# Two fused model blocks on one core: expert rows only for filled slots, the down product in two parts, the row copy on ScalarE, and routing taken into the output product

## The chip, the core and the metric

The kernel runs on one core of a Trainium2 chip. The metric is the device time of one execution in microseconds. All data are float32. Engines are named as in the profile: PE (TensorE), DVE (VectorE), ACT (ScalarE), POOL (GpSimd) and SP (SyncE, which here only issues loads).

## The reference

The input is 512 tokens of width 1024 and 256 context tokens. A first block (modulated norms, a two-branch scan mixer, a gated feed-forward) runs once; the change does not touch it, apart from a fill that was issued beside its scan. A second block runs for two layers, each with its own weights:

```python
for l in range(2):
    mix = token_mixer(x)                  # four branches, gates, then merged @ w_o[l]
    x = layernorm(alpha * x + mix)
    x = layernorm(alpha * x + hier_moe(x))

def hier_moe(x):                          # 512 tokens, 32 experts in 4 groups of 8
    g  = top1(softmax(x @ w_rg + b_rg))   # group
    e  = top2 within the group            # so 1024 assignments of a token to an expert
    w  = group prob * normalised top-2 probs
    for each assignment: y = (silu(x @ w_gate[e]) * (x @ w_up[e])) @ w_down[e]
    return sum over the two assignments of w * y
```

w_gate and w_up are 1024 x 256 for each expert, w_down is 256 x 1024.

## The kernel before

Each engine has its own instruction stream, written out by hand, and semaphores between them; there is no scheduler. A rendezvous of four engines stands between the stages. SP loads all large weights in 2 MB chunks into a ring of four slots (`load`, L222): a chunk is loaded when PE has counted its slot free (`chunk_free`), and whoever reads it waits with `landed`. A float32 product is done in one of two ways. `mm` multiplies full float32 operands, which PE executes as two instructions a product. `mm3` (L175) takes each operand as a high part rounded to the short float32 type and a low remainder, and does three passes: high x high, high x low, low x high. The parts of a weight chunk are made by ACT (a converting copy to the high part) and DVE (chunk minus high part, written in place); for the projections that is `split_hi` and `split_lo`, in units of a quarter chunk.

The gate stage (`gate_pe`, `gate_act`, `gate_dve`) ends in the output product merged @ w_o in two column halves of 512: for each half the four row tiles of 128 tokens are accumulated in turn over the four quarter chunks (L1897 to L1911). DVE adds each finished tile to the residual and takes its statistics. After a rendezvous the routing (`route_*`) normalises the four tiles, turns each on PE, multiplies it with the router weights (tokens as the stationary operand, 36 columns), and then picks group and experts on DVE; PE counts with triangular and all-one matrices how many earlier assignments each expert has (its rank), DVE places each assignment into a slot, and one more PE product makes a table of 80 slots by 44 blocks (32 experts and 12 overflow blocks) with the token of each slot. Empty slots hold token 0, and their rows are computed like the others. The overflow blocks run only if an expert has more than 80 assignments; in the profiled execution it has not.

The experts stage is a loop over pairs of experts. For expert b, PE does `up(b)` (24 passes of gate and up in two halves), turns the rows of expert b+1 (`turn_x`), does `down(b-1)`, and turns the hidden rows of b (`turn_h`):

```python
def body(b, c, n, it):        # PE
    up(b, c, n)
    turn_x(1 - c, n + 1, it)
    down(b - 1, 1 - c, n - 1, it)
    turn_h(b, c)
```

ACT makes the high half of the next expert's weights (`w_hi`, twice), the silu, the high part of the rows, the copy of the turned hidden rows, and issues the store of 80 result rows to `y_rows` in DRAM. DVE makes the low parts (`w_lo`, twice, and `x_lo`), the product of the hidden halves, and copies the result rows of `down` from PSUM to `yb`. POOL gathers the 80 rows of an expert from `x_rows` by an indirect DMA through the token table, into one of two buffers. SP queues the loads in the order up(b+1), down(b), up(b+2), down(b+1). The down weights are used in full float32 as they land. After the last expert POOL gathers the two result rows of each token by eight indirect DMAs (`comb`), PE combines them with diagonal matrices of weights, and DVE adds the residual and normalises.

## Time and profile before

| What | Value |
|---|---|
| Time, median of 3 runs | 3342.2 us (3337.06 to 3348.68) |
| Profiled execution, its own time | 3341.87 us |
| Its span, first to last instruction | 3340.0 us |
| Busy in the span | PE 2833.9, DVE 1409.0, ACT 991.5, POOL 194.3 us |
| Mean granted TensorE clock | 0.912 of 2.4 GHz |
| Moved by DMA | 419.16 MB, mean 125 GB/s |

The span is the first block, up to about 1100 us, and two layers of the second. Busy times are sums over stages that have different limits, so they say little by themselves; the stages have to be read one by one. Matmul times of the profile overlap, so the distance from one start to the next is what a pass costs.

### The profile page before, as it was taken

The numbers are of one execution on the slowest core, as the hardware profiler recorded it, in microseconds if no ns is written. First come the engines' busy times: TensorE is split into PE (matmuls) and PEld (weight loads), VectorE is DVE, ScalarE is ACT, GpSimd is POOL, SyncE is SP. The second block draws the span as 40 slices with busy tenths as digits, with TensorE's granted clock in tenths as the row PEclk, the third lists the DMA queues.
The fourth block names the chain that finished last, engine by engine and source line by source line (L and its number), as shares of the span: only waits on it lengthen the run. The fifth ranks groups of instructions, "written<-read, shape, count | busy, mean of one in ns | idle before, by whom it ended". The sixth has DMA issues, their size and how long they took to land. (4 is left out here: it accounts for less than half of the span.)

```text
span 3340.0 us, 31022 instructions
## 1 busy us (share of the span) xinstructions
PE 2833.9 (85%) x10872; PEld 1818.9 (54%) x10872; DVE 1409.0 (42%) x2118; ACT 991.5 (30%) x1579; POOL 194.3 (6%) x202
## 2 busy tenths in 40 slices
PE   7899877579999588889986999858978999589885
PEld 1464455257777366467774444425745777444442
DVE  0104177332223256333344556523643333455554
ACT  1101222132222344332222444314343222144441
POOL 0000000000000000000001113100000000011110
PEclk9899988789999799799996999978988999599997
DMA  8301200113213202022223999920201221299994
GB/s 315 117 26 51 76 23 1 54 51 101 76 63 104 76 26 76 1 88 76 76 90 100 335 331 351 328 86 32 101 1 63 76 76 63 77 310 326 331 325 142
DMA packets 262713, 419.16 MB, mean 125 GB/s; under 512 B 17399, under 2 KB 179207, under 8 KB 262535
## 3 DMA queue, kind: packets, MB, share of 16 engines
q1 hardware_dynamic: 236448, 340.55, 30.7%
q10 hardware_dynamic: 17703, 47.76, 3.9%
q0 software_dynamic: 8448, 29.37, 3.0%
q8 instruction: 67, 1.10, 0.1%
q14 instruction: 47, 0.39, 0.0%
HBM read 390.37 MB, written 31.20 MB: 126 GB/s over the span
## 5 line engine op out<-in xcount | busy, mean ns | idle before, releaser
L179 PE MATMUL banks<-arena_parts,hT_parts 128*128 128x512 f32 x1056 | 438.8, 416 | 40.2 <-DVE ring_parts L209 28.7
L181 PE MATMUL banks<-arena_parts,ring_parts 128*128 128x512 f32 x1056 | 416.1, 394 | 0.0
L2448 DVE TENSOR_TENSOR ring_parts<-ring,hT_parts 128x2048 fp32r<-128x2048 f32 x128 | 292.5, 2286 | 289.8 <-ACT hT_parts L2364 289.8
L179 PE MATMUL banks<-hT_parts,arena_parts 128*80 128x512 f32 (+1 forms) x880 | 356.6, 405 | 43.1 <-DVE hT_parts L2445 18.6
L209 DVE TENSOR_TENSOR ring_parts<-ring,hT_parts 128x1024 fp32r<-128x1024 f32 x156 | 191.2, 1226 | 444.0 <-ACT hT_parts L205 441.2
L155 PE MATMUL banks<-ring,arena 128*80 128x512 f32 (+3 forms) x776 | 358.1, 607 | 15.8 <-DMA ring<-in_w_mod 11.6
L180 PE MATMUL banks<-ring_parts,arena_parts 128*80 128x512 f32 (+1 forms) x880 | 350.9, 399 | 0.0
L2364 ACT ACTIVATE hT_parts<-ring 128x2048 fp32r<-128x2048 f32 x128 | 244.0, 1907 | 350.4 <-DMA ring<-in_w_exp_up 332.9
L180 PE MATMUL banks<-hT_parts 128*128 128x512 f32 x864 | 338.6, 392 | 0.0
L205 ACT ACTIVATE hT_parts<-ring 128x1024 fp32r<-128x1024 f32 x156 | 165.1, 1058 | 504.1 <-PE banks L181 494.5
L155 PE MATMUL banks<-arena 128*128 128x512 f32 (+4 forms) x616 | 211.1, 484 | 62.1 <-DMA arena<-y_rows,arena 26.3
L179 PEld LDWEIGHTS banks<-arena_parts,hT_parts 128*128 128x128 f32 x1056 | 200.6, 190 | 109.5 <-issue 67.8
L155 PE MATMUL banks<-ring,hT 128*128 128x512 f32 (+3 forms) x672 | 253.9, 536 | 3.2 <-ACT hT L990 2.1
L181 PEld LDWEIGHTS banks<-arena_parts,ring_parts 128*128 128x128 f32 x1056 | 200.5, 190 | 43.9
L155 PEld LDWEIGHTS banks<-ring,arena 128*80 128x80 f32 (+2 forms) x776 | 106.6, 145 | 197.8 <-issue 178.2
L179 PEld LDWEIGHTS banks<-hT_parts,arena_parts 128*80 128x80 f32 (+1 forms) x880 | 147.7, 168 | 113.8 <-issue 56.0
L181 PE MATMUL banks<-hT_parts 128*80 128x512 f32 x512 | 204.7, 400 | 0.0
L155 PEld LDWEIGHTS banks<-ring,hT 128*128 128x128 f32 x672 | 126.7, 204 | 125.8 <-issue 122.6
L180 PEld LDWEIGHTS banks<-hT_parts 128*128 128x128 f32 x864 | 164.1, 190 | 43.5 <-issue 11.5
L155 PEld LDWEIGHTS banks<-arena 128*128 128x128 f32 (+2 forms) x616 | 108.6, 206 | 129.5 <-issue 57.1
L180 PEld LDWEIGHTS banks<-ring_parts,arena_parts 128*80 128x80 f32 (+1 forms) x880 | 147.7, 168 | 52.9 <-issue 3.0
L181 PE MATMUL banks<-hT_parts,arena_parts 128*128 128x512 f32 x368 | 145.0, 394 | 0.0
(422 smaller groups left out, 3264.4 us busy)
## 6 DMA issues: line engine op xcount, KB each, us to landing
ring<-in_w_exp_gate SPq DMA_DIRECT2D x64, 1024.0 KB, 6.7
ring<-in_w_exp_up SPq DMA_DIRECT2D x64, 1024.0 KB, 10.6
ring<-in_w_exp_down SPq DMA_DIRECT2D x128, 512.0 KB, 8.4
ring<-in_w_in SPq DMA_DIRECT2D x58, 1024.0 KB, 7.0
ring<-in_w_mod SPq DMA_DIRECT2D x24, 1024.0 KB, 8.8
y_rows<-arena ACTq DMA_DIRECT2D x64, 320.0 KB, 6.3
ring<-in_w_gate SPq DMA_DIRECT2D x11, 1024.0 KB, 5.5
ring<-in_w_up SPq DMA_DIRECT2D x11, 1024.0 KB, 8.0
```

The lines of the kernel that those rows point to most:

```text
L155: last = nc.tensor.matmul(out, l, r, start=(i == 0), stop=(i == len(pairs) - 1))
L179: nc.tensor.matmul(out, lh, rh, start=start and i == 0, stop=False)
L180: nc.tensor.matmul(out, lh, rl, start=False, stop=False)
L181: last = nc.tensor.matmul(out, ll, rh, start=False, stop=stop and i == len(terms) - 1)
L205: nc.scalar.activation(hi_unit(s[1]), unit_of(ring, n, q), ACT.Copy).then_inc(S("unit_hi"), 1)
L209: nc.vector.tensor_tensor(unit_of(ring_r, n, q), unit_of(ring, n, q), hi_unit(s[1]).bitcast(F32), ALU.subtract).then_inc(S("unit_lo"), 1)
L2364: return A_(ew_hi[:, h, :, :], half_of(ring, n, h), ACT.Copy)
L2448: return V.tensor_tensor(half_of(ring_r, n, h), half_of(ring, n, h), ew_hi[:, h, :, :].bitcast(F32), ALU.subtract)
```

## The change

It has five parts.

- Routing is taken into the output product. The second column half of w_o is done tile by tile (`wo_tile_pe`), from an own high part of the weights, and the normalisation, turning and logits of a tile come between the products of later tiles; the rendezvous between the stages is gone. The router weights are loaded earlier, from ACT's queue, after the last sigmoids. The logits are made with the router weights as the stationary operand (36 x 128), shifted by the bias on ACT and turned back. The counts are six products over several tiles at once instead of fourteen, and the placing on DVE has fewer steps, with the list of overflow blocks moved behind it.
- The slot table has -1 in empty slots, and the gathers have a bounds check that lets such an index pass. The slots of an expert are spread over the 80 partitions, rank r at partition 5 (r mod 16) + r div 16 (`slot_rank`). One slot of an empty expert points at a spare row.
- The result rows go back by an indirect DMA from POOL, filled slots alone, straight to the row of their assignment in `y_rows`, now 2 x 512 rows and a spare one. The combining reads them with eight plain loads from ACT's queue. The fill of the overflow rows is gone.
- The down product is done by `mm3`: ACT makes the high part of the down weights (`d_hi`), DVE the low part (`d_lo`) and that of the turned hidden rows (`h_lo`).
- The copy of the result rows from PSUM is ACT's (`rows`), not DVE's.

The ring is four tensors instead of one. The core of the diff:

```diff
-            for j in range(2):
-                n = N_WO + j
-                for q in range(4):
...
-                    for i in range(LT):
-                        last = mm3(ps[:, 2 * i + j, :], [(mg_hi[:, k, tok_of(i)], mg_lo[:, k, tok_of(i)], hi_cols(q, e, 0, HB), slot_lo(n)[:, k, :])
...
+        def wo_tile_pe(pe, i):
+
+            if i >= 2:
+                pe.wait_ge(S("wo_free"), i - 1)
+            for q in range(4):
+                if i == 0:
+                    pe.wait_ge(S("unit_lo"), U_GT + 36 + q + 1)
+                last = mm3(ps[:, 4 + i % 2, :], [(mg_hi[:, k, tok_of(i)], mg_lo[:, k, tok_of(i)], wo_hi[:, q, e, :], slot_lo(N_WO + 1)[:, k, :])
+                                                 for e, k in enumerate((2 * q, 2 * q + 1))], q == 0, q == 3)
+            last.then_inc(S("wo_acc"), 1)
+            if i == LT - 1:
...
+                if j == 7:
+                    route_load(act, lay)
...
-            gate_run(9, split, merged_part)
+            landed(act, N_WO + 1, R)
+            for q in range(4):
+                nc.scalar.activation(wo_hi[:, q, :, :], wo_unit(ring, q), ACT.Copy).then_inc(S("unit_hi"), 1)
...
+        def route_load(act, lay):
...
+            act.wait_ge(S("wrt_in"), 4 * 16)
             for i in range(LT):
+                act.wait_ge(S("ln1_var"), i + 1)
+                A_(stat[:, i:i + 1], mv[:, i, 1:2], ACT.Sqrt, bias=eps_b[:, :]).then_inc(S("ln1_std"), 1)
...
+                if i:
+                    shifted(i - 1)
+            shifted(LT - 1)
...
+            for i in range(LT):
+                wo_tile_pe(pe, i)
                 if i:
-                    logits(i - 1)
-            logits(LT - 1).then_inc(S("lg_acc"), 1)
+                    turn_tile(i - 1)
+                if i >= 2:
+                    logits(i - 2)
+            logits(LT - 2)
+            pe.wait_ge(S("wo_free"), LT - 1)
+            back(0)
+            back(1)
+            turn_tile(LT - 1)
+            back(2)
+            logits(LT - 1)
+            back(LT - 1).then_inc(S("lg_acc"), 1)
...
-            for i in range(LT):
-                mm(ps[:, 3, NE * i:NE * (i + 1)], [(u_lt[:, :], ohs[:, i, :])] + [(ones[:, :], ohs[:, j, :]) for j in range(i)])
-            mm(ps[:, 3, 128:160], [(ones[:, :], ohs[:, j, :]) for j in range(LT)]).then_inc(S("rank_acc"), 1)
+
+            def count(c0, c1, before, tiles, start=False, stop=False):
+                return nc.tensor.matmul(ps[:, 3, c0:c1], before[:, :], ohs[:, tiles, :].rearrange("p t n -> p (t n)"), start=start, stop=stop)
+
+            for m in range(LT):
+                count(NE * (m + 1), NE * (LT + 1), ones, slice(0, LT - m), start=(m == 0))
+            count(NE, NE * LT, u_lt, slice(1, LT))
+            count(0, NE, u_lt, slice(0, 1), stop=True).then_inc(S("rank_acc"), 1)
...
+            wo_tile_dve(dve, 0)
+            for i in range(1, LT):
+                ln_tile(dve, "ln1", i - 1)
+                wo_tile_dve(dve, i)
+            ln_tile(dve, "ln1", LT - 1)
...
-            V.tensor_scalar(over_n, cnt, CAP + 0.5, None, ALU.is_gt)
-            dr()
-            for m in range(2, (LAT - 1) // CAP + 1):
-                V.scalar_tensor_tensor(over_n, cnt, m * CAP + 0.5, over_n, ALU.is_gt, ALU.add)
-                dr()
+            V.tensor_tensor(over_t, cnt[:, None, :].to_broadcast([P, MORE, NE]), past[:, 0, :][:, :, None].to_broadcast([P, MORE, NE]), ALU.is_gt)
+            dr()
+            V.tensor_reduce(over_n, over_t.rearrange("p m e -> p e m"), AX.X, ALU.add)
+            dr()
...
-            V.tensor_copy(b_, q_)
-            dr()
-            for m in range(2, (LAT - 1) // CAP + 1):
-                V.scalar_tensor_tensor(q_, r_, m * CAP - 0.5, q_, ALU.is_gt, ALU.add)
-                dr()
...
             dve.wait_ge(S("tab_acc"), 1)
-            V.tensor_copy(tok_tab, ps[0:CAP, 6, 0:XBLK])
+            V.tensor_scalar(tab_f, ps[0:CAP, 6, 0:XBLK], -1.0, None, ALU.add)
+            dr()
+            V.tensor_scalar(tab_t, tab_f, LAT - 0.5, -float(LAT), ALU.is_gt, ALU.mult)
+            V.tensor_scalar(tab_0, tab_f[0:1, :], 0.0, 2.0 * LAT + 1.0, ALU.is_lt, ALU.mult)
+            dr()
+            V.tensor_tensor(tab_t, tab_t, tab_f, ALU.add)
+            dr()
+            V.tensor_scalar(tab_t[0:1, :], tab_t[0:1, :], 0.0, None, ALU.max)
...
         def route_pool(pool):
+            pool.wait_ge(S("chosen"), 1)
+            nc.gpsimd.iota(slot_rank, pattern=[[1, 16], [16, CAP // 16]], base=0, channel_multiplier=0, allow_small_or_imprecise_dtypes=True).then_inc(S("slots_in"), 1)
+            nc.gpsimd.memset(xg, 0.0)
+            pool.drain()
...
-            def rows_out(c, w):
+            def rows_out(c, n):
+                w = dn_rows(ring_r, n)
                 for h in range(2):
-                    last = mm(ps[0:CAP, 4 + h, :], [(e_ht[:, c, f, :], w[:, f, h * HB:(h + 1) * HB]) for f in range(2)])
+                    at = slice(h * HB, (h + 1) * HB)
+                    last = mm3(ps[0:CAP, 4 + h, :], [(ht_hi[:, c, f, :], ht_lo[:, c, f, :], dn_hi[:, f, at], w[:, f, at]) for f in range(2)], True, True)
                 return last
...
-            def down(b, c, n, it):
-                j, r = ex_down(n), R + it
-                landed(pe, j, r)
+            def down(b, c, n):
+                pe.wait_ge(S("ex_dl"), b + 1)
...
+            def down_hi(n):
+                return A_(dn_hi, dn_rows(ring, n), ACT.Copy)
+
+            def copy_rows(c):
+                return A_(yb[:, c, :].rearrange("p (a n) -> p a n", a=2), ps[0:CAP, 4:6, :], ACT.Copy)
...
+            def d_hi(b, n, it):
+                landed(act, ex_down(n), R + it)
+                down_hi(ex_down(n)).then_inc(S("ex_dh"), 1)
+
+            def rows(b, c):
+                act.wait_ge(S("ex_dn"), b + 1)
+                act.wait_ge(S("yb_free"), b + 1)
+                copy_rows(c).then_inc(S("ex_yb"), 1)
...
             def body(b, c, n, it):
+                d_hi(b - 1, n - 1, it)
                 w_hi(b + 1, n + 1, it, 0)
                 silu(b, c)
                 x_hi(b + 1, 1 - c)
                 w_hi(b + 1, n + 1, it, 1)
+                rows(b - 1, 1 - c)
                 copy_h(b, c)
-                store(b - 1, 1 - c)
 
             def last():
                 b = NE - 1
+                d_hi(b - 1, b - 1, 0)
                 silu(b, 1)
+                rows(b - 1, 0)
+                d_hi(b, b, 0)
                 copy_h(b, 1)
-                store(b - 1, 0)
-                store(b, 1)
+                rows(b, 1)
...
+            act.wait_ge(S("yb_free"), NE + 2)
+            for i in range(LT):
+                for j in range(2):
+                    act.dma_start(comb[:, i, j, :], y_rows[j * LAT + i * P:j * LAT + (i + 1) * P, :]).then_inc(S(f"comb_in{i}"), 16)
...
+            def down_lo(n):
+                return V.tensor_tensor(dn_rows(ring_r, n), dn_rows(ring, n), dn_hi.bitcast(F32), ALU.subtract)
...
             def body(b, c, n, it):
+                d_lo(b - 1, n - 1)
                 w_lo(b + 1, n + 1, 0)
                 mult(b, c)
                 x_lo(b + 1, 1 - c)
                 w_lo(b + 1, n + 1, 1)
-                rows(b - 1, 1 - c, n - 1, it)
+                h_lo(b, c)
 
             def last():
                 b = NE - 1
+                d_lo(b - 1, b - 1)
                 mult(b, 1)
-                rows(b - 1, 0, b - 1, 0)
-                rows(b, 1, b, 0)
+                d_lo(b, b)
+                h_lo(b, 1)
...
                 return g.indirect_dma_start(out=xg[:, c, :], out_offset=None, in_=x_rows,
-                                            in_offset=bass.IndirectOffsetOnAxis(ap=tok_cur[c].bitcast(U32), axis=0))
+                                            in_offset=bass.IndirectOffsetOnAxis(ap=tok_cur[c].bitcast(U32), axis=0),
+                                            bounds_check=LAT - 1, oob_is_err=False)
+
+            def put(b, c):
+                g.tensor_copy(row_cur[c], column(row_tab, b))
+                pool.drain()
+                return g.indirect_dma_start(out=y_rows, out_offset=bass.IndirectOffsetOnAxis(ap=row_cur[c].bitcast(U32), axis=0),
+                                            in_=yb[:, c, :], in_offset=None, bounds_check=2 * LAT, oob_is_err=False)
...
+            def scatter(b, c):
+                pool.wait_ge(S("ex_yb"), b + 2)
+                put(b, c).then_inc(S(f"yb_out{c}"), 16)
+
+            def stored(b, c):
+                pool.wait_ge(S(f"yb_out{c}"), 16 * ((b - c) // 2) + 16 + 8 * NE * lay if isinstance(b, int) else b * 8 + (16 - 8 * c) + lay * (8 * NE))
+                pool.sem_inc(S("yb_free"), 1)
...
+            gather(2, 0)
+            gather(3, 1)
+            gather(4, 0)
+            scatter(0, 0)
+            with pool.Fori(0, NE // 2 - 3, 1) as it:
+                for c in (1, 0):
+                    b = it * 2 + (2 - c)
+                    gather(b + 4, c)
+                    stored(b - 1, 1 - c)
+                    scatter(b, c)
...
-            pool.wait_ge(S("y_fill"), 16 * -(-OVER * CAP // LAT))
-            for c in range(2):
-                pool.wait_ge(S(f"yb_out{c}"), 16 * (NE // 2 + 1))
-            for i in range(LT):
-                for j in range(2):
-                    g.indirect_dma_start(out=comb[:, i, j, :], out_offset=None, in_=y_rows,
-                                         in_offset=bass.IndirectOffsetOnAxis(ap=row_i[:, j * LT + i:j * LT + i + 1].bitcast(U32), axis=0)).then_inc(S(f"comb_in{i}"), 16)
```

The loop over experts on ACT, the engine that gets the down weights' high part and the row copy. Before, for one expert (high weights, silu, high rows, high weights, hidden rows, store):

```order
L2364 ACTIVATE hT_parts<-ring 128x2048
L2367 ACTIVATE hT<-banks 80x256
L2376 REGISTER_ALU
L2361 ACTIVATE arena_parts<-banks 128x640
L2364 ACTIVATE hT_parts<-ring 128x2048
L2370 ACTIVATE arena<-banks 128x160
L2373 ISA
L2373 DMA y_rows<-arena 80x1024
```

And now:

```order
L2456 ACTIVATE arena_parts<-ring 128x2048
L2447 ACTIVATE hT_parts<-ring 128x2048
L2450 ACTIVATE hT<-banks 80x256
L2462 REGISTER_ALU
L2444 ACTIVATE arena_parts<-banks 128x640
L2447 ACTIVATE hT_parts<-ring 128x2048
L2459 ACTIVATE arena<-banks 80x1024
L2453 ACTIVATE arena_parts<-banks 128x160
```

The split of the down weights (L2456) stands at the head, the row copy (L2459) ahead of the hidden rows, and the store has left the queue.

The same loop on POOL, which issues the indirect DMAs. Before, one gather for each expert:

```order
L2524 ISA
L2524 COPY arena<-arena 80x1
L2526 DMA arena<-x_rows,arena 80x1024
```

And now a gather, a wait for an earlier store, and a scatter:

```order
L2637 ISA
L2637 COPY arena<-arena 80x1
L2639 DMA arena<-x_rows,arena 80x1024
L2659 ISA
L2644 ISA
L2644 COPY arena<-arena 80x1
L2646 DMA y_rows<-arena 1025x1024
```

The queue now holds two index copies and two indirect DMAs an expert, and the scatter waits for ACT's row copy.

PE in the routing of a layer. Before, after the last pass of w_o, the turning (L2051), the logits and the bias product (L155) of the four tiles:

```order
L181 MATMUL banks<-hT_parts,arena_parts 128x512
L2051 MATMUL banks<-ident,x_res 128x128 x16
L155 MATMUL banks<-arena,hT 128x36 x8
L155 MATMUL banks<-arena,ones 128x36
L2051 MATMUL banks<-ident,x_res 128x128 x8
```

And now, from the last pass of the last w_o tile on (L2094 turns a tile, L156 makes logits, L2105 turns them back):

```order
L182 MATMUL banks<-arena_parts 128x512
L2094 MATMUL banks<-ident,x_res 128x128 x8
L156 MATMUL banks<-hT,arena 36x128 x16
L2105 MATMUL banks<-ident,arena 128x36 x2
L2094 MATMUL banks<-ident,x_res 128x128 x8
L2105 MATMUL banks<-ident,arena 128x36
L156 MATMUL banks<-hT,arena 36x128 x8
L2105 MATMUL banks<-ident,arena 128x36
```

Two tiles are turned and one has its logits before that point, between the products of tiles 2 and 3; behind the last pass there remain two turnings and three tiles' logits.

## Rows read from the trace of the kernel before

**Rows 1.** Busy time, clock and DMA by stretch: w_o, routing, experts of layer 2.

```profile
core 0: us, PE busy (x) PEld busy (x) DVE busy (x) ACT busy (x) POOL busy (x), PEclk, DMA share, GB/s
2799.60:2844.60 45.00, 44.77 (x190) 36.38 (x188) 18.06 (x23) 8.72 (x9) 0.00 (x0) 0.96 0.19 64
2844.60:2907.70 63.10, 32.06 (x150) 30.59 (x149) 28.50 (x108) 6.68 (x10) 1.33 (x3) 0.53 0.28 91
2914.00:3285.60 371.60, 335.79 (x1336) 173.18 (x1336) 212.04 (x166) 153.80 (x158) 57.88 (x59) 0.98 0.94 305
```

**Rows 2.** DMA queues: packets, MB, share of sixteen engines' span (SP, ACT, POOL).

```profile
q1 hardware_dynamic: 236448, 340.55, 30.7%
q10 hardware_dynamic: 17703, 47.76, 3.9%
q0 software_dynamic: 8448, 29.37, 3.0%
```

**Rows 3.** SP's load issues (L224): count, ns, first and last start; layers 1, 2.

```profile
L224 SPq DMA_DIRECT2D ring<-in_w_exp_up x27: 532/568/990, 1832.1 to 2122.9; - x27
...
L224 SPq DMA_DIRECT2D ring<-in_w_exp_up x26: 532/532/1174, 2942.5 to 3232.2; - x26
```

**Rows 4.** Chain of waits, layer 2, one pair of experts: start, us, what.

```profile
3058.36 10.71 DMA ring<-in_w_exp_up
...
3081.08 10.76 DMA ring<-in_w_exp_up
```

**Rows 5.** Timeline, PE, one expert: start, us, engine, line, operation, tiles, shapes.

```profile
3069.40 0.77 PE L2265 MATMUL banks<-ident,arena 80*128 80x80 f32 x8 [0.30 <-issue]
...
3070.00 3.60 PE L155 MATMUL banks<-ring,arena 128*80 128x512 f32 x8
...
3074.62 0.45 PE L179 MATMUL banks<-hT_parts,arena_parts 128*80 128x512 f32 x1 [0.46 <-DVE hT_parts L2445]
...
3079.99 0.39 PE L181 MATMUL banks<-hT_parts 128*80 128x512 f32 x1
```

**Rows 6.** Groups by shape, experts of layer 2, ACT and DVE: busy us, mean ns.

```profile
L2364 ACT ACTIVATE hT_parts<-ring 128x2048 fp32r<-128x2048 f32 x62 | 118.3, 1907 | 181.4 <-DMA ring<-in_w_exp_up 173.2 <-PE banks L181 8.2
...
L2448 DVE TENSOR_TENSOR ring_parts<-ring,hT_parts 128x2048 fp32r<-128x2048 f32 x63 | 144.0, 2286 | 148.0 <-ACT hT_parts L2364 148.0
L2454 DVE COPY arena<-banks 80x1024 f32<-80x1024 f32 x32 | 38.8, 1214 | 7.0 <-PE banks L155 7.0
```

**Rows 7.** POOL's gather: ns min/median/max of all; and one beside DVE in the timeline.

```profile
L2526 POOL DMA_INDIRECT arena<-x_rows,arena x64: 924/2121/3327, 1792.6 to 3244.1; - x64
...
3071.13 2.29 DVE L2448 TENSOR_TENSOR ring_parts<-ring,hT_parts 128x2048 fp32r<-128x2048 f32 x1 [4.61 <-ACT hT_parts L2364]
...
3071.36 2.85 POOL L2526 DMA_INDIRECT arena<-x_rows,arena  x1 [0.85 <-issue]
```

**Rows 8.** Timelines of PE, ACT and DVE through the routing of layer 2.

```profile
2844.39 0.39 PE L181 MATMUL banks<-hT_parts,arena_parts 128*128 128x512 f32 x1
...
2849.74 3.42 ACTq L2028 DMA_DIRECT2D arena<-in_b_router_group  x1
...
2849.96 1.28 DVE L2021 SCALAR_TENSOR_TENSOR x_res<-x_res,stat,arena 128x1024 f32<-128x1024 f32 x1
...
2861.41 3.47 PE L155 MATMUL banks<-arena,hT 128*128 128x36 f32 x16
...
2865.37 1.97 PE L2051 MATMUL banks<-ident,x_res 128*128 128x128 f32 x8
...
2875.33 0.31 DVE L2075 COPY arena<-banks 128x144 f32<-128x144 f32 x1 [16.24 <-PE banks L155]
...
2888.54 0.29 DVE L2124 COPY arena<-banks 128x128 f32<-128x128 f32 x1 [6.31 <-PE banks L155]
...
2899.95 2.36 PE L155 MATMUL banks<-arena 128*80 128x44 f32 x16 [11.44 <-DVEq L2184]
```

**Rows 9.** Timeline, end of layer 2: the last down product and the combining on PE.

```profile
3281.89 3.63 PE L155 MATMUL banks<-ring,arena 128*80 128x512 f32 x8 [0.94 <-DVE arena L2454]
...
3296.82 16.58 PE L155 MATMUL banks<-arena 128*128 128x512 f32 x32 [11.30 <-DMA arena<-y_rows,arena]
```

More of the change, by code:

```diff
@@ L2041, in route_pe, with turn_tile @@
         def route_pe(pe):
-            def logits(i):
-                pe.wait_ge(S("m_copied"), i + 1)
-                return mm(ps[:, 2, 64 * i:64 * i + 36], [(hT[:, k, tok_of(i)], w_rt[:, k, :]) for k in range(KD)] + [(ones[0:1, :], b_rt[0:1, :])])
-            for i in range(LT):
+            def turn_tile(i):
                 pe.wait_ge(S("ln1_rows"), i + 1)
+                pe.wait_ge(S("wo_half"), LT)
                 if i >= 2:
@@ L2532, in gather @@
                 rows(b, c).then_inc(S(f"xg_in{c}"), 16)
+            def scatter(b, c):
[4 more added lines that the diff above has]
+                pool.sem_inc(S("yb_free"), 1)
             gather(0, 0, True)
             gather(1, 1, True)
-            with pool.Fori(0, NE // 2 - 1, 1) as it:
-                for c in range(2):
-                    gather(it * 2 + (c + 2), c)
+            gather(2, 0)
[8 more added lines that the diff above has]
+                    scatter(b, c)
+            for b in range(NE - 5, NE):
+                if b + 4 < NE:
+                    gather(b + 4, b % 2)
+                stored(b - 1, 1 - b % 2)
+                scatter(b, b % 2)
+            stored(NE - 1, 1)
             with overflows(pool):
```

290 lines of the change are left out of this document (162 added, 128 removed).

## The prediction

> **What bounds the kernel now.** I read the stages first, by busy time in stretches, because the page's averages mix stages with different limits. Of the second layer's end the rows give three stretches: the output product w_o, the routing behind it, and the 32 experts [rows 1]. In w_o TensorE is busy throughout at a granted clock of 0.96, nearly all of it at the 2.4 GHz level. In the routing it is busy half of the 63 us, at 0.53, nearly all at the 1.2 GHz level. In the experts the DMA share is 0.94 and TensorE's busy sum is also nine tenths of the stretch: two limits close together.
>
> The DMA queues then say what the transfers cost [rows 2]. The weights' queue moved 340.55 MB in 30.7% of sixteen engines' span, which is 332 GB/s; ScalarE's queue, which carries the row stores, gives 366 GB/s, and the software queue, which carries the row gathers, 293 GB/s. An expert moves 3.146 MB of weights (9.47 us), gathers 80 rows of 4 KB (0.328 MB, 1.12 us) and stores as many (0.90 us): 11.49 us. The loads' own pace agrees [rows 3]: 26 periods in 290.8 us in layer 1 and 25 in 289.7 us in layer 2, 11.19 and 11.59, mean 11.39 us an expert. So the experts run at the pace of the DMA engines.
>
> The chain of waits shows the second limit [rows 4]: a weight slot is landed at 3069.07 (start plus duration) and loaded anew at 3081.08, 12.0 us of conversion, product and issue later, and the load takes 10.7 us. One slot serves two experts, so twice the period is 12.0 us plus the load's latency; the latency is long because transfers queue. Third, TensorE by itself [rows 5]: from its row transposes to the down product 0.60 us, to the first gate-and-up pass another 4.62, of which eight passes of the down product are some 3.44, and then 24 passes from 3074.62 to 3079.99, 0.2335 us from pass to pass, 5.6 us: 10.8 us with its short waits.
>
> **The change, part by part.**
>
> Rows moved. There are 1024 assignments for 32 experts, so 32 filled slots an expert on the mean, instead of 80, each way. At the software queue's 293 GB/s a filled 0.131 MB costs 0.45 us; gather and scatter together 0.90 instead of 2.02 us. The DMA time becomes 10.37 us an expert, 1.12 less. That holds if an index out of bounds moves nothing, which no row before shows; the other end is that all 80 are still moved, and the store at the slower queue's rate adds 0.22 us. I take the first: the gather's rate is per byte moved, and rows are its packets.
>
> Down product. Four full float32 products become twelve passes over high and low parts: 12 x 0.2335 = 2.8 us for 3.44, 0.64 us off TensorE. The price is on the other engines [rows 6]: ScalarE gains a third split of 2048 columns (1.91 us) and the row copy, for which there is no row on ScalarE; half of its 2048-column conversion gives 0.95, VectorE's own copy 1.21, and I take 1.0, as the conversion on the same engine is nearest. VectorE gains a third subtraction (2.29) and one of 160 columns (under 0.4), and loses the copy (1.21). What they do already is 153.8 and 212.0 us in the stretch of 32 experts [rows 1], 4.8 and 6.6 us each; that becomes 7.7 us on ScalarE and 8.1 on VectorE, under 10.4. In the loop the order is benign: the split of the down weights waits for a chunk queued ahead of the up chunk that the next split waits for, and it runs while TensorE does the gate and up passes. TensorE alone would need 10.8 - 0.64, 10.2 us or less.
>
> So three bounds lie together: DMA 10.37, TensorE 10.2, and the slot's loop (12.0 plus a latency of 2 MB at 332 GB/s, 6.3 us, with some 2.2 us of other rows, remainder and completion) / 2 = 10.25. I take 10.45 us, a little over the highest: 0.94 us less than now, on 31 periods in each of two layers: **-58 us**. Ends: -69 (all 1.12) and +14 (nothing skipped).
>
> The store on GpSimd. POOL now gathers and scatters for each expert. The gather's descriptor work took 0.92 us at best and 2.12 at the median [rows 7]; the example shows why: the POOL instruction starts at 3071.36 inside VectorE's subtraction from 3071.13 to 3073.42 and ends 0.79 us after it, so it did nothing till then. Two such, each with the 0.85 us before it and a one-column index copy of tenths, make 6 us at the median and 8.4 at the longest: under the period, so I cost it at nothing. The cover is that rows are gathered two experts ahead and two row buffers are stored in turn; without it, every late store holds ScalarE's row copy, and with it the down product. The Trainium skill, page "SBUF — State Buffer", section "Who interferes with whom", says that a VectorE instruction with two SBUF inputs contends with a GpSimd instruction that reads SBUF, and its summary advises hardware queues for a DMA that runs under VectorE; the row agrees with the first. Followed to its end, with a whole subtraction in front of each POOL instruction, it speaks against this change, and the sum by it is that of the last rival.
>
> Routing. Today the last w_o pass starts at 2844.39, the first tile is normalised at 2851.24, and VectorE has the logits at 2875.33: 30.9 us [rows 8]. The change does the second half of w_o tile by tile, so that the normalisation, transposes and logits of three tiles lie beside products. Left behind the last pass: statistics and normalisation of the last tile, behind ScalarE's copies (I keep 6.85 us, today's figure), 1.97 for eight transposes, about 1.0 for the copy (half of ScalarE's 1.91), 3.47 for one tile's logits, about 0.9 for bias, turning back and signals: 14.2 us. Tile 2's turning and two sets of logits fit into the 6.85, at half of the shown prices 4.5 us. Put between products: two tiles' transposes and one set of logits, (2 x 1.97 + 3.47) / 2 = 3.7 us, halved for the clock of 0.96 instead of 0.53. So 17.9 for 30.9, -13.0. The logits are now 36 x 128 instead of 128 x 36; at half the price the term is 2 us better, which I leave to the range. The rank counts go from 14 products to 6: 6.31 us of VectorE's wait become 2.7, -3.6. From ranks to placed slots, 11.41 us hold 39 VectorE instructions, 0.29 each; the change leaves 22 and moves the overflow list behind TensorE's table product of 2.36 us. 17 x 0.29 is 5.0; the wide ones stay, so I take -4.0. The two tables need four dependent steps more, +1.3. Added in front: the router's four loads are issued by ScalarE between the last sigmoid and the merged parts; one such issue took 3.42 us [rows 8]. The first quarter of w_o, 24 passes of 0.23 us, covers most; between 0 and 3.4 I take +1.5. Per layer -17.8, **-35 us** for two; ends -45 and -25.
>
> Tail. Today the last down product starts at 3281.89 and the combining starts at 3296.82 [rows 9]. For the last expert nothing hides the third split and subtraction: ScalarE copies rows, splits 1.9, VectorE subtracts 2.3 before TensorE may begin, about +4; the passes give back 0.6; the scatter through POOL costs about 2 more than ScalarE's queue, and the plain loads of the combining save about 1 against indirect ones. +5 a layer, **+10 us**; ends 0 and +16. The fill of the overflow rows that goes away lay beside the first block's scan and counts as nothing; should the engines have waited for it, it would be a gain.
>
> Sum: -58 - 35 + 10 = -83 on the profiled execution's 3341.9 us (span 3340.0), which is 0.3 us under the median of the runs: **3259 us**.
>
> **Rivals.**
> - Latency instead of bandwidth: with fewer bytes queued the DMA engines run dry between loads, or POOL's late scatter holds ScalarE. Then the period stays at about 10.9: -30 instead of -58, 3287 us. For it: three bounds within 0.4 us of each other. Against: at the new pace a down chunk is still landing when the next up chunk is issued. Chance 0.15.
> - All in phase: DMA at 10.2, logits at half price, tail free: -70, -42 and +5, 3235 or lower, 3210 at the end of the range's terms. Chance 0.11.
> - The filter does not spare the transfers: period 11.6, +14 - 35 + 10, 3331 us, about 0.3% faster. Chance 0.06.
> - Slower: POOL becomes the bound. If each of its four instructions an expert sits behind one whole subtraction of 2.29 us, as the row of 3071.36 did in part, two rounds of 2.29 + 0.85 + (0.92 + 2.29) are 12.7 us an expert: +1.3 x 62 = +81, with -35 + 10 elsewhere 3398 us. It decides from a period of 11.8 us on, where it eats the other gains. For it: VectorE's two-input work rises from 4.6 to 6.9 us an expert. Against: the median of 2.12 shows that most gathers lose less than one subtraction. Chance 0.08.
>
> **How the numbers follow.** The forecast has the remaining 0.60, and covers about 3235 to 3285 by its terms. A range of 3215 to 3315 takes in the latency rival and most of the good one, and leaves out the last two and the tips. Bound for telling a change: 0.3%, 10 us. Faster: 0.60 + 0.15 + 0.11 and a third of the 0.06, 0.88; same 0.04; slower 0.08.
>
> **What would show it.** Right: loads issued every 10.3 to 10.6 us; about 8.4 MB less on the software queue's stores and none from ScalarE's; TensorE's down passes 0.23 us apart; from the last w_o pass to VectorE's logits some 14 us; the last expert's down product later by 4 us. Wrong: a period that stays over 11 with the DMA share near 1 (nothing skipped), with the share below 0.9 and ScalarE waiting for weights (latency), or with POOL busy or blocked from end to end and ScalarE's row copy waiting for free row buffers (POOL).

## The result: slower by 1.1%, where 2.5% faster was forecast

The changed kernel takes 3382.1 us (median of 6 runs, 3365.2 to 3384.8), the kernel before 3342.1 (6 runs, 3337.1 to 3348.7): 1.0111 times the time, 95% interval 1.0086 to 1.0135. The forecast was 3259 us, with a range to 3315; the time lies outside it, on the side of the last rival. The profiled execution takes 3382.14 us, its span is 3380.4, 40.4 more than before.

I first ask in which stage the 40.4 us arose. The marks are the same instructions in both timelines: ScalarE's last sigmoid of a layer's gates, the experts' first and last row turn on TensorE (the transposes of an expert's gathered rows, `turn_x`), the first combined tile on VectorE, and the end. All columns are microseconds.

| stretch | before | after | difference | forecast |
|---|---|---|---|---|
| start to the last sigmoid, layer 1 | 1687.0 | 1705.7 | +18.7 | 0 |
| to the first row turn (w_o and routing) | 109.7 | 91.9 | -17.8 | -17.8 |
| first to last row turn (31 experts) | 348.2 | 377.4 | +29.2 | -29 |
| to the first combined tile | 39.9 | 44.7 | +4.8 | +5 |
| to the last sigmoid, layer 2 | 611.8 | 615.9 | +4.1 | 0 |
| w_o and routing, layer 2 | 111.1 | 90.3 | -20.9 | -17.8 |
| 31 experts, layer 2 | 358.3 | 377.5 | +19.2 | -29 |
| to the first combined tile | 37.1 | 39.2 | +2.1 | +5 |
| to the end | 36.9 | 37.9 | +1.0 | 0 |

Routing and tail came near the forecast. Two kinds of line did not: the experts lost 48.4 us instead of gaining 58, and 22.8 us went in stages whose code the change leaves almost as it was.

**The experts.** SP's load issues of after, the answer to [rows 3]; layer 1, then layer 2:

```profile
L225 SPq DMA_DIRECT2D ring<-in_w_exp_up x27: 532/533/637, 1832.3 to 2149.6; - x27
...
L225 SPq DMA_DIRECT2D ring<-in_w_exp_up x27: 532/533/535, 2950.0 to 3266.6; - x27
```

26 periods in 317.3 and in 316.6 us: 12.20 and 12.18 us an expert, against 11.19 and 11.59, and 10.45 forecast. The bytes fell as planned. The DMA queues of after (the answer to [rows 2]; packets, MB, share of sixteen engines' span) and the experts' stretch (the answer to [rows 1], third row):

```profile
q1 hardware_dynamic: 236448, 340.55, 30.2%
q10 hardware_dynamic: 13871, 31.24, 2.5%
q0 software_dynamic: 12288, 16.81, 1.6%
```

```profile
core 0: us, PE busy (x) PEld busy (x) DVE busy (x) ACT busy (x) POOL busy (x), PEclk, DMA share, GB/s
2914.00:3285.60 371.60, 304.76 (x1353) 185.81 (x1354) 245.27 (x212) 221.10 (x203) 128.62 (x113) 0.91 0.79 258
```

Gathers and scatters together move 16.81 MB; twice 2048 filled rows of 4 KB are 16.78, so the empty slots moved nothing. Before, the same queue carried 29.37 MB: 20.97 for 64 gathers of 80 rows and 8.39 for the combining's gathers. The DMA share falls from 0.94 to 0.79: the DMA engines no longer set the pace. The waits in 2940 to 3240 us (who waited for whom; us in total, times, longest) say who does:

```profile
POOL arena L2639 <- DMA y_rows<-arena: 98.5, 21, 6.5
ACT arena L2459 <- POOLq L2660: 90.4, 19, 5.7
POOL y_rows L2646 <- issue: 58.8, 16, 5.1
DVE arena_parts L2564 <- ACT arena_parts L2453: 56.6, 19, 4.7
PEld banks L2346 <- DMA arena<-x_rows,arena: 30.3, 15, 4.4
```

L2639 is POOL's gather, L2646 its scatter, L2660 the signal that a row buffer is free, L2459 ScalarE's row copy, L2453 its copy of the turned hidden rows. The gather waits for the scatter's rows to land, ScalarE for the free buffer, VectorE for ScalarE, TensorE for gathered rows. That is the wait that the prediction gave as the sign of its last rival. POOL's timeline in the same stretch (start, us, what); L2637 and L2644 copy an index column, and between each copy and the DMA that reads it stands a drain, L2638 ahead of the gather and L2645 ahead of the scatter:

```profile
3083.93 0.98 POOL L2639 DMA_INDIRECT arena<-x_rows,arena  x1 [5.57 <-DMA y_rows<-arena]
3084.90 0.20 POOL L2644 COPY arena<-arena 80x1 int32 x1
3087.75 2.38 POOL L2646 DMA_INDIRECT y_rows<-arena  x1 [2.65 <-issue]
3090.12 1.43 POOL L2637 COPY arena<-arena 80x1 int32 x1
3095.94 0.98 POOL L2639 DMA_INDIRECT arena<-x_rows,arena  x1 [4.38 <-DMA y_rows<-arena]
```

From one gather to the next are 12.0 us, and POOL works in 5.0 of them. Between an index copy and the indirect DMA behind it it stands still: 2.65 us before the scatter, 4.38 before the gather. The views of the scatter's line and of the drain's line, each for the one instruction of this example:

```profile
DMA to landing us min/median/max: 7.3/7.3/7.3
...
L2638 POOLq DRAIN  x1: 7184/7184/7184, 3088.0 to 3088.0; - x1
```

The scatter of 3087.75 lands 7.33 us later, at 3095.08; the drain, begun at 3087.97, ends at 3095.16, and the gather starts at 3095.94. The drain outlasts the copy of 3090.12 by 3.6 us and ends 0.08 us after the landing. This is no single case: of the change's 126 indirect DMAs that have another ahead of them in the same layer, none starts before that one has landed, and 113 start 0.85 to 0.89 us after it; the other 13, ahead of which it had landed earlier, start 0.90 to 0.93 us after their index copy. Over the whole run the median from issue to landing is 3.8 us for the gathers and 6.8 for the scatters. That is theory A, with the drain as the cause, for which the experiments below were made.

**The stages that were not changed.** A cause of the 22.8 us shows in the count of matmuls in equal stretches of the first block and of layer 1's gates, before:

```profile
720.00:940.00 220.00, 215.02 (x938) 175.00 (x937) 61.57 (x59) 56.19 (x62) 0.00 (x0) 1.00 0.26 81
1490.00:1680.00 190.00, 187.72 (x729) 136.22 (x728) 66.02 (x76) 46.16 (x55) 0.00 (x0) 1.00 0.20 67
```

and after:

```profile
720.00:940.00 220.00, 215.31 (x914) 170.66 (x913) 59.10 (x57) 54.02 (x59) 0.00 (x0) 1.00 0.24 77
1490.00:1680.00 190.00, 187.37 (x710) 132.68 (x709) 63.71 (x74) 46.41 (x56) 0.00 (x0) 1.00 0.21 71
```

TensorE is busy throughout and the granted clock is 1.00, the 2.4 GHz level, in both; yet 2.6% fewer matmuls go through. At 800 us the passes of 128x512 start 0.2267 us apart before (30 passes from 799.74 to 806.54) and 0.2335 after (20 from 799.66 to 804.33). The code there is the same; what differs is the ring: four tensors behind the arena (the large shared buffer of intermediate data) instead of one ahead of it, so that a slot starts 100,000 bytes, no multiple of 64, further on. That is theory R.

### The profile page after: what moved, and what is told of

Same layout as the page of the kernel before. It is cut to its first block and busy times, and to the rows that moved or that the text cites. A ratio compares the mean times of both kernels' runs of the same rounds, so it can differ in the third digit from the quotient of the medians.

```text
span 3380.4 us, 31955 instructions
## 1 busy us (share of the span) xinstructions
PE 2830.2 (84%) x11088; PEld 1849.6 (55%) x11088; DVE 1498.5 (44%) x2176; ACT 1163.6 (34%) x1715; POOL 310.8 (9%) x318
## 3 DMA queue, kind: packets, MB, share of 16 engines
q0 software_dynamic: 12288, 16.81, 1.6%
## 5 line engine op out<-in xcount | busy, mean ns | idle before, releaser
L180 PE MATMUL banks<-arena_parts,hT_parts 128*128 128x512 f32 x1056 | 442.0, 419 | 40.1 <-DVE ring_parts L210 28.6
L181 PE MATMUL banks<-ring_parts,arena_parts 128*80 128x512 f32 (+1 forms) x1136 | 467.6, 412 | 0.0
L210 DVE TENSOR_TENSOR ring_parts<-ring,hT_parts 128x1024 fp32r<-128x1024 f32 x148 | 181.3, 1225 | 422.9 <-ACT hT_parts L206 419.5
L180 PE MATMUL banks<-hT_parts,arena_parts 128*80 128x512 f32 (+1 forms) x816 | 332.1, 407 | 31.8 <-DVE ring_parts L2554 11.0
L206 ACT ACTIVATE hT_parts<-ring 128x1024 fp32r<-128x1024 f32 x148 | 156.6, 1058 | 480.0 <-PE banks L182 479.2
L156 PE MATMUL banks<-ring,hT 128*128 128x512 f32 (+3 forms) x672 | 255.3, 538 | 3.2 <-ACT hT L991 2.1
L156 PE MATMUL banks<-arena 128*128 128x512 f32 (+4 forms) x616 | 211.1, 485 | 51.1 <-DMA arena<-y_rows 22.7
L181 PEld LDWEIGHTS banks<-ring_parts,arena_parts 128*80 128x80 f32 (+1 forms) x1136 | 192.7, 170 | 74.5 <-issue 11.4
L156 PEld LDWEIGHTS banks<-ring,hT 128*128 128x128 f32 x672 | 127.5, 206 | 126.3 <-issue 123.1
L181 PEld LDWEIGHTS banks<-hT_parts 128*128 128x128 f32 x864 | 164.3, 190 | 47.4 <-issue 11.5
L180 PEld LDWEIGHTS banks<-hT_parts,arena_parts 128*80 128x80 f32 (+1 forms) x816 | 135.3, 166 | 97.8 <-issue 38.7
L2560 DVE TENSOR_TENSOR ring_parts<-ring,arena_parts 128x2048 fp32r<-128x2048 f32 x64 | 146.6, 2291 | 86.6 <-ACT arena_parts L2456 86.6
L180 PE MATMUL banks<-arena_parts 128*80 128x512 f32 (+1 forms) x320 | 147.0, 459 | 40.2 <-DVE ring_parts L2560 29.4
L156 PEld LDWEIGHTS banks<-arena 128*128 128x128 f32 (+2 forms) x616 | 109.8, 209 | 119.3 <-issue 58.2
L2459 ACT ACTIVATE arena<-banks 80x1024 f32<-80x1024 f32 x64 | 65.3, 1021 | 245.0 <-POOLq L2660 221.1
```

What stands on the lines that cost most here:

```text
L156: last = nc.tensor.matmul(out, l, r, start=(i == 0), stop=(i == len(pairs) - 1))
L180: nc.tensor.matmul(out, lh, rh, start=start and i == 0, stop=False)
L181: nc.tensor.matmul(out, lh, rl, start=False, stop=False)
L206: nc.scalar.activation(hi_unit(s[1]), unit_of(ring, n, q), ACT.Copy).then_inc(S("unit_hi"), 1)
L210: nc.vector.tensor_tensor(unit_of(ring_r, n, q), unit_of(ring, n, q), hi_unit(s[1]).bitcast(F32), ALU.subtract).then_inc(S("unit_lo"), 1)
L2459: return A_(yb[:, c, :].rearrange("p (a n) -> p a n", a=2), ps[0:CAP, 4:6, :], ACT.Copy)
```

## The experiments

Ratios are to runs of the kernel before, taken beside each experiment. "Period" is 1/30 of the time from the second to the last row turn of a layer; the change has 12.1 by that count, the kernel before 11.1 and 11.5.

**e1: the change without index copies and drains.** POOL's loop is written out, so the index column needs no register; only the overflow blocks, which do not run here, keep copy and drain. The scatter (`put`) is edited like the gather:

```diff
-                g.tensor_copy(tok_cur[c], column(tok_tab, b))
-                pool.drain()
+                at = column(tok_tab, b)
+                if not isinstance(b, int):
...
-                                            in_offset=bass.IndirectOffsetOnAxis(ap=tok_cur[c].bitcast(U32), axis=0),
+                                            in_offset=bass.IndirectOffsetOnAxis(ap=at.bitcast(U32), axis=0),
...
-            with pool.Fori(0, NE // 2 - 3, 1) as it:
...
+            for b in range(1, NE):
```

> The changed kernel with POOL's expert loop written out, so that each gather and scatter reads its index column where it lies: the two index copies and the two drains an expert are gone, all else stays. Theory A (the drain between the index copy and the indirect DMA waits until the queue's earlier transfer has landed, so gather and scatter run strictly one after the other): the loads of up chunks come every 10.4 to 10.8 us instead of 12.19, about 1.5 x 62 = 95 us less, 3275 to 3300 us. Theory A' (the indirect DMA itself waits for the earlier one of its queue): the period stays at 11.8 to 12.2, 3360 us or more. Theory B (VectorE's two-input subtractions hold POOL's descriptor work): the two copies of 0.2 and 1.4 us and the drains' own 0.9 each go, but each DMA still takes 2 us or more behind a subtraction: 11 to 11.5 us, 3310 to 3345 us.

Measured: 3277.8 us (4 runs, 3267.7 to 3287.9), 0.9821 of before, interval 0.9775 to 0.9868; against the change 104 us less, 97 by the two ratios. The period is 10.62 in both layers, and of the 126 indirect DMAs 96 now start before the one ahead has landed. Theory A; B's 3310 to 3345 and A' fall. In the profiled executions the experts' two stretches are 89 us shorter together; the rest is spread over the other stages. The waits of 2900 to 3190 us in e1 show what has taken POOL's place:

```profile
POOL arena L2642 <- PE banks L2346: 110.6, 23, 6.3
ACT hT_parts L2447 <- DMA ring<-in_w_exp_up: 76.8, 27, 3.6
DVE ring_parts L2554 <- ACT hT_parts L2447: 65.3, 30, 3.1
```

POOL now waits for TensorE to have turned the rows, the right way round, and ScalarE for the weights, as before the change. POOL's DMAs did not become quicker: the gathers' mean rose from 1070 to 1818 ns, the scatters' is 1648 for 1704 (groups of e1: busy us, mean ns, idle before them):

```profile
L2642 POOL DMA_INDIRECT arena<-x_rows,arena x64 | 116.4, 1818 | 337.1 <-PE banks L2346 258.5 <-DMA y_rows<-arena 52.2 <-DVEq L149 25.8
L2652 POOL DMA_INDIRECT y_rows<-arena x64 | 105.5, 1648 | 191.6 <-ACT arena L2459 191.6
```

The Trainium skill, page "DMA: Bandwidth & Descriptors", section "Two DMAs through the same engine are not ordered", says that the descriptors within one queue of one DMA engine start in order but are pipelined. e1 agrees in so far as the queue takes a second DMA while the first is under way: its gather of 3051.21 us lands 7.3 us later, at 3058.5, and the scatter behind it starts at 3056.13. How the descriptors of the two mix is not shown.

**e2: e1 with the drains alone put back.**

```diff
                     g.tensor_copy(tok_cur[c], at)
-                    pool.drain()
                     at = tok_cur[c]
+                pool.drain()
...
```

> As e1, without the index copies, but with the two drains an expert kept in front of the indirect DMAs. Theory A: the wait for the earlier landing comes back, the copies alone lay partly beside it: a period of 11.5 to 12.2 us, 3345 to 3385 us. Theory B: the drains cost 0.9 us each and are hidden, so the time is that of e1 within 10 us.

Measured: one execution, 3367.5 us; periods 12.16 and 11.97. Its group of gathers again waits for the scatter's landing:

```profile
L2642 POOL DMA_INDIRECT arena<-x_rows,arena x64 | 68.2, 1066 | 383.7 <-DMA y_rows<-arena 296.4 <-PE banks L2346 36.6 <-DVEq L149 25.9
```

The drain alone takes back 90 of the 104 us, and with it returns the wait of 296.4 us. None of its 126 indirect DMAs starts before the landing of the one ahead; 112 start 0.85 to 0.89 us after it. The loop is written out as in e1, so the loop's form is not the cause, and the drains alone make nearly all of the loss. What the copies are worth is not shown: the one execution lies within the change's own 3365.2 to 3384.8.

**e3 and e4: the place of the ring.** e3 gives the kernel before the four ring tensors behind the arena; e4 puts the change's ahead of it:

```diff
-                ("arena", [P, ARENA]),
-                *((f"ring{i}", [P, KD, HB]) for i in range(SLOTS)))]
+                *((f"ring{i}", [P, KD, HB]) for i in range(SLOTS)),
+                ("arena", [P, ARENA]))]
```

> The kernel before with nothing changed but the weight ring: four tensors that lie behind the arena in SBUF, instead of one ahead of it, as the change has it. Theory R (the place of the weights in SBUF makes TensorE's passes of 128x512 slower, 0.2334 instead of 0.2267 us, also in the stages that the change doesn't touch): slower than before by 15 to 25 us, 3357 to 3367, with 0.2334 us from pass to pass in the stretch 800 to 812 us. Theory R' (the pace is that of the execution, not of the kernel): the same time as before within 10 us.

> The changed kernel with the four ring tensors ahead of the arena, as the one ring was before; nothing else. Theory R: 0.2267 us from pass to pass at 800 us again, 15 to 20 us less than the change, about 3363; the experts' period stays at 12.2. Theory R': the time of the change, 3382, or wherever the execution falls between 3365 and 3385, without relation to the order of the tensors.

Measured: e3 3353.9 us (10 runs, 3338.5 to 3367.8), 1.0047 of before (1.0025 to 1.0070); e4 3353.5 (10 runs, 3345.2 to 3357.4), 1.0044 (1.0024 to 1.0063), where the change has 1.0111: some 22 us less by the ratios, 28.6 by the medians, more than the 15 to 20 expected. Stretches of e3, then e4:

```profile
720.00:940.00 220.00, 214.82 (x912) 169.97 (x911) 59.67 (x58) 54.73 (x62) 0.00 (x0) 1.00 0.24 77
1490.00:1680.00 190.00, 187.35 (x716) 133.88 (x715) 65.29 (x75) 46.11 (x55) 0.00 (x0) 1.00 0.23 78
```

```profile
720.00:940.00 220.00, 214.87 (x938) 174.86 (x937) 61.52 (x59) 56.18 (x62) 0.00 (x0) 1.00 0.25 81
1490.00:1680.00 190.00, 187.75 (x735) 137.26 (x734) 64.61 (x74) 45.84 (x55) 0.00 (x0) 1.00 0.21 75
```

912 and 716 matmuls with the ring behind, 938 and 735 with it ahead, whatever the rest of the kernel; the median distance of two passes of 128x512 between 780 and 860 us is 0.234 us in e3 and 0.227 in e4. The pace follows the place, theory R; e3's cost of 14 us is just under what was expected. By stage the place shows in the first stretch of the table alone: start to the last sigmoid of layer 1 takes 1683.7 to 1692.9 us in the seven profiled kernels with the slots ahead, 1699.7 to 1705.7 in the five that have them behind the row of 100,000 bytes. The same stretch of layer 2 takes 602.6 to 612.5 and 607.2 to 617.1: these overlap, so the table's +4.1 there is not shown to be the ring's. In e4 the experts' period stays at 12.07 and 11.98: the two losses are apart.

**e5: alignment alone.**

```diff
-ARENA = 25000
+ARENA = 25008
```

> e1 with the arena 25,008 instead of 25,000 floats wide: its row is then 100,032 bytes, a multiple of 64, and the four weight slots behind it start on such a multiple again, as they did before the change; they stay behind the arena. Theory R1 (the start address of the slots sets TensorE's pace in the 128x512 passes): 15 to 28 us less than e1, 3250 to 3263 us, and about 2% more passes than in e1 in the stretch 1490 to 1680 us (714 there). Theory R2 (it is the order of the tensors, not their alignment): the time of e1, 3268 to 3288 us.

Measured: 3264.9 us (4 runs, 3263.9 to 3266.4), 12.9 under e1, between the two theories. 726 matmuls from 1490 to 1680 us (714 in e1) as R1 has it, but 921 from 720 to 940, a third of the way from 914 (e1) to 938. With the order kept, a shift by 32 bytes changed the pace, so the address counts; since the slots now start on a multiple of 64 and the pace is not back, it is not only the remainder by 64. The shift also moves the tensors behind the ring, and the change moves the arena as well as the slots; which of them counts, and what about the place, stays open.

**e6 and e10: e1 and e4 together.**

> e1 with the four weight slots ahead of the arena, as in e4. The gains of e1 and e4 lie in different places (POOL's chain in the experts; TensorE's passes outside), so they add: 3250 to 3263 us by R1 and by R2. If e4's gain came from the experts' chain: no more than e1, 3278.

> e6 once more, beside e11 on the same chip, for a closer comparison: 3247 to 3263 us.

Measured: 3252.0 us (4 runs, 3247.2 to 3263.4), 0.9752 of before (0.9722 to 0.9781), and again 3260.1 (6 runs, 3250.0 to 3268.2), 0.9762 (0.9733 to 0.9791), both as expected. The periods are 10.48 and 10.54, and again 10.59 and 10.73. The two gains add.

**e7 and e11: the tail.** For the last expert the high part goes to the buffer of the gate-and-up weights:

```diff
                 silu(b, 1)
+                d_hi(b, b, 0, dn_end)
+                copy_h(b, 1)
                 rows(b - 1, 0)
-                d_hi(b, b, 0)
-                copy_h(b, 1)
                 rows(b, 1)
...
```

> e6, and for the last expert of a layer the high part of the down weights goes into the buffer of the gate-and-up weights, which is free by then, so that ScalarE splits and VectorE subtracts beside the down product of the expert before, not after it. Theory T (the third split and subtraction stand alone on the path of the last expert, as the term of the tail says): 3.5 to 5 us a layer, 7 to 10 us less than e6. Rival: the last expert's down product then waits for its hidden rows or the free row bank, and the gain is under 3 us.

> e7 once more. In e7's profile the stretch from the last expert's row turn to the first combined tile was 3.8 us shorter in layer 1 and 4.4 in layer 2 than in e6, but the medians did not differ. Theory T: 8 us less than e10 in the median of more runs. Rival: what the tail gives is taken back elsewhere, and the two agree within 3 us.

Measured: 3253.5 us (4 runs, 3249.2 to 3256.5), no gain against e6; and again 3245.1 (5 runs, 3241.6 to 3247.2), 15 under e10. The stretch from the last row turn to the first combined tile is shorter in both pairs: 38.2 and 33.7 us for 42.0 and 38.1, and 38.1 and 33.2 for 42.1 and 39.0. So theory T by stage, 8 to 10 us; by the total the first comparison shows nothing and the second more than the stage can explain. In the two profiled executions of the second pair, 8.2 us of the difference lie before layer 1's last sigmoid, in code that this edit leaves alone; so the size of the gain in the total stays open. e11, 0.9725 of before (0.9695 to 0.9756), is the fastest version here.

**e8: e1 with the down product in full float32** (no `d_hi`, `d_lo`, `h_lo`; `mm3` becomes `mm`).

> e1 with the down product in four full float32 products as before the change: no split of the down weights and of the hidden rows; the row copy stays on ScalarE. Theory A's remainder (after the drains the experts are bound by the loads: 10.62 us with ScalarE waiting for the up chunk): the same time as e1 within 10 us. Rival P (TensorE bounds them, 0.64 us an expert more): a period of 11.0 to 11.3, 3300 to 3318 us. Rival B (fewer two-input subtractions on VectorE free POOL): a shorter period than 10.62, 10.4 or less, 3265 us or less.

Measured: 3286.7 us (4 runs, 3279.3 to 3289.7), 9 over e1, with periods of 10.77 and 10.79. That is inside the 10 us of the first theory and far from P's period; the product in parts is worth 0.16 us an expert, some 10 us, of which the tails take 6 back (39.6 and 33.9 us from last turn to first combined tile, 41.3 and 38.4 in e1). Rival B falls here: one of three large subtractions is gone, the scatter's mean falls from 1648 to 1148 ns, the gather's does not (1875 for 1818), and the period does not shorten.

**e9: the kernel before, without copies and drains.**

> The kernel before with its gathers written out in the same way, so that POOL's index copies and drains go there too. Theory A: before the change POOL's queue holds gathers alone, each a whole expert behind the one before, which has long landed; a drain waits for nothing there, and the time stays that of before within 10 us, 3330 to 3350 us, with loads every 11.1 to 11.6 us. If copies or drains as such cost time on POOL: faster by more than 10 us.

Measured: 3352.6 us (10 runs, 3338.0 to 3361.0), 1.0039 of before (1.0016 to 1.0063). Just outside the expectation, on the slow side: no gain, as theory A has it, but periods of 11.69 and 11.59. The reason that the expectation gives, that a drain waits for nothing in the kernel before, does not hold throughout (see below): what e9 shows is that taking the waits away gains nothing there. Without copy and drain each gather goes out earlier and meets the weight loads at another point; that this is the reason was not tried.

## Why the prediction was wrong

**The step that failed** is "The store on GpSimd": two rounds of descriptor work, "6 us at the median and 8.4 at the longest: under the period, so I cost it at nothing". The work was counted about right: 5.0 us in the example, beside two starts. What was not counted is the transfers' time. I took the 0.85 us in front of a gather [rows 7] for a price of the instruction; it is only the least that the drain takes. With a drain ahead of each DMA the two latencies, 3.8 and 6.8 us at the median, enter POOL's loop one after the other, and with 0.85 to 0.89 us from each landing to the next start the loop is some 12.3 us, beside the measured 12.1. The cover that I named, two buffers, was used up by it: the free signal stands behind a drain too. The term was 0 in the sum; it is 12.1 - 10.62 = 1.5 us on each of 62 periods, some 92 us, and the experts' stretches of e1 are 89 us shorter.

The trace before held the hint in two places. One is the start of layer 2's experts, where the second gather follows the first at once; the other is the steady state of layer 1:

```profile
2903.65 0.95 POOL L2526 DMA_INDIRECT arena<-x_rows,arena  x1 [0.84 <-issue]
2904.61 0.20 POOL L2524 COPY arena<-arena 80x1 int32<-80x1 int32 x1
2908.45 0.92 POOL L2526 DMA_INDIRECT arena<-x_rows,arena  x1 [3.65 <-issue]
...
2071.85 2.87 POOL L2526 DMA_INDIRECT arena<-x_rows,arena  x1 [3.60 <-issue]
2078.67 0.18 POOL L2524 COPY arena<-arena 80x1 int32 x1 [3.96 <-PE banks L2265]
2082.75 2.95 POOL L2526 DMA_INDIRECT arena<-x_rows,arena  x1 [3.90 <-issue]
```

With nothing under way the wait is 0.84 us; with a gather on its way, whose rows TensorE begins to turn at 2907.68, it is 3.65. In layer 1 the gather of 2071.85 lands 10.1 us later, at 2081.96, and the next starts 0.79 us after that: the last nine gathers of the layer wait 3.0 to 4.4 us in this way. The example of [rows 7] is from a stretch where the earlier gather had landed. In the kernel before taking them away gains nothing (e9): one gather an expert, landing and wait included, takes 10.9 us here, just the pace at which the experts run.

**The terms one by one.**
- Rows moved: right, empty slots move nothing. In the change the DMA engines ceased to bind, at a share of 0.79; with POOL out of the way the share in e1's experts is 0.92 again, at 10.62 us an expert (line below), where it was 0.94 before.
- The period of 10.45 from three bounds: about right once POOL is out of the way, 10.62 in e1, 10.48 and 10.54 in e6, 10.59 and 10.73 in its repetition. By row turns the kernel before has 11.14 and 11.45, 11.29 at the mean, so the gain is 0.6 to 0.8 us, not the forecast's 0.94.

```profile
2870.00:3200.00 330.00, 298.37 (x1392) 182.47 (x1392) 247.56 (x191) 231.83 (x213) 107.29 (x59) 0.98 0.92 304
```

- Down product: ScalarE's row copy took 1.02 us (1.0 taken), passes 0.23 us apart. Worth 0.16 us an expert by e8, less than its 0.64 us on TensorE. That the loads are next there fits ScalarE's wait for them in e1, 76.8 us, and the share of 0.92; no run changes the loads.
- Routing: right, -38.7 us for -35. From the last w_o pass to VectorE's logits 12.3 us (14.2 expected, 30.9 in [rows 8]), the rank counts hold VectorE for 2.89 us (2.7 for 6.31), and the table product comes 7.4 us behind the ranks (7.4 for 11.4):

```profile
2901.09 0.17 DVE L2147 COPY arena<-banks 128x16 f32<-128x16 f32 x1 [5.37 <-PE banks L2105]
...
2910.72 0.29 DVE L2195 COPY arena<-banks 128x128 f32<-128x128 f32 x1 [2.89 <-PE banks L2125]
```

- Tail: +4.8 and +2.1 for +5 a layer (the parts given add up to 4.4), by the cause named: the last down product waits 5.05 us for the late split (PE of after, the answer to [rows 9]), and e7 takes it away.

```profile
3322.64 0.69 PE L180 MATMUL banks<-arena_parts 128*80 128x512 f32 x1 [5.05 <-DVE arena_parts L2564]
```

- Not costed at all: the ring's new place, read in the diff as a renaming. 14 us by e3, 22 by the ratios of e4, of the table's 22.8.

So the change without its drains and copies, with the ring where it was, is e6, 3252 and 3260 us, beside a forecast of 3259. That it comes so near is partly luck: in e6's profiled execution the experts give 47 us for the forecast's 58, routing 40 for 35, the tail costs 3 for 10, and 7 us come from stages that were forecast at nothing.

**The rivals.** The slower one named the right place and the right sign, POOL as the bound and ScalarE waiting for buffers, and nearly the period, 12.7 for 12.2, by the wrong mechanism: VectorE blocking POOL. The Trainium skill, page "SBUF — State Buffer", section "Who interferes with whom", on which its price leaned, says that a VectorE instruction with two SBUF inputs contends with a GpSimd instruction that reads SBUF. e8's shorter scatters agree with that; its gathers did not get shorter, and its period shows that what contention there is stays hidden. At 0.08 the rival's chance was too low, because its one price was argued down by the gather's median. The latency rival named a late scatter too, but at a period of 10.9 and without a price for the wait.

## What to carry to other kernels

Before a second kind of DMA is put on a queue whose instructions are kept in order by a drain, compare all the waits in front of its DMAs, not one example: where the next one came while the last was still on its way, the wait was up to 4.4 us instead of 0.84, and in the change each DMA paid 4.0 us at the median. An index that can be read where it lies needs neither copy nor drain (e1). And an edit that moves tensors in SBUF is a change of its own: compare the matmul counts of equal stretches in stages that nobody touched.

## What the runs showed of the hardware

- POOL's drain in front of an indirect DMA lasts until the queue's earlier indirect DMA has landed: in the change 113 of 126 such DMAs start 0.85 to 0.89 us after that landing, in e2 112 of 126, and none before it in either. In the kernel before the wait is 0.84 us where the earlier gather had landed, and up to 4.4 where it had not. Without the drain gather and scatter overlap on the same queue: 96 of 126 start before the landing (e1).
- An indirect DMA whose index is over its bounds check moves no bytes for that row: 16.81 MB on the software queue for 2 x 2048 filled rows of 4 KB, where 2 x 5120 slots were asked for.
- Where weight slots and arena lie in SBUF changes TensorE's pace by some 2.5% at the full granted clock: 912 to 915 matmuls in 220 us with the weight slots behind a row of 100,000 bytes, 921 behind one of 100,032, 937 or 938 with the slots ahead of it. What about the place counts stays open.
